# A hybrid decoder layer on eight cores: merged branches transposed inside the last branch's projection, norm weights applied by feature, one norm's row spread by TensorE, and matmuls of ones ahead of the first work

## The chip, the cores and the metric

The kernel runs on the 8 cores of one Trainium2 chip, two dies of four cores. All cores run one program on different data, and there is no exchange between them. The time is the device time of the slowest core, in microseconds (us). A core has TensorE (PE, with its weight loads shown as PEld), VectorE (DVE), ScalarE (ACT), GpSimd (POOL) and SyncE (SP), which here only issues transfers. Every engine runs its own list of instructions in order and waits on semaphores.

## The reference

One decoder layer on a (1, 512, 1024) float32 input. Three causal token mixers run on one normalised input, are merged by gates and projected; a SwiGLU feed-forward network follows.

```python
h = rmsnorm(x, norm_mix_pre)
(a_q, a_kc, a_vc, a_ks, a_vs, a_kw, a_vw, a_g,
 b_q, b_k, b_v, b_r, b_lr, c_q, c_k, c_v, mg) = split(h @ w_in)
o_a = nsa_mixer(...)      # compressed, selected and window attention
o_b = gla_mixer(...)      # gated linear attention
o_c = moba_mixer(...)     # block attention
g = sigmoid(mg)           # one gate per branch and feature
merged = g[0] * (o_a @ w_branch_a) + g[1] * (o_b @ w_branch_b) + g[2] * (o_c @ w_branch_c)
x = x + rmsnorm(merged @ w_out, norm_mix_post)
h = rmsnorm(x, norm_ffn_pre)
gate, up = split(h @ w_ffn_in)
x = x + rmsnorm((silu(gate) * up) @ w_ffn_out, norm_ffn_post)

# rmsnorm(v, w) = v * rsqrt(mean(v * v) + 1e-6) * w
```

## The kernel before

**Tiling.** Each core owns 64 of the 512 tokens (`OWN`). It computes keys and values of all the context that its tokens see, and everything else for its own 64 tokens alone. A row of 1024 features of 64 tokens lies as 128 partitions by 512: the left half of the features on partitions 0 to 63, the right half on 64 to 127.

**Weights.** They come in chunks of up to 128 x 1024 float32 (512 KB), in the order of `ORDER`: `av`, `kc`, `gk0`, `gk1`, `vc`, `ba`, `ks` and so on through the mixers, then `wb`, `wa`, `wc` (the branch projections), `wo` (the output projection), `fi0` to `fi5` (feed-forward in) and `fo` (out). SyncE issues one transfer for each chunk (`fetch`). It waits until the chunk that last used the buffer is consumed, and until the chunk `FLIGHT` places earlier has landed. TensorE works the chunks off in the same order (`chunk(c)`). The projections of all tokens use a split: ScalarE writes a high part of a chunk (`w_hi`), VectorE the low part (`w_lo`), and three matmuls replace one. Two pairs of such buffers exist.

**The head.** `av` is the first group: 3 chunks, 8 tiles of features. It needs the input (`xT`), its high and low part (`h_hi`, `h_lo`) and the split weights. The squares of the input are summed on ScalarE and VectorE, and folded on TensorE inside `kc` at its sixth tile. VectorE and GpSimd make the reciprocal root of it (`rstd`), then the rows that depend on it: `rb`, `av`, `lr`. `rank_rows()` on TensorE transposes `lr` and `rb`; it stands in the list inside group `gk0` behind its first tile. VectorE then copies `x_rstd_rows`, scales `kx`, splits the weights of `gk1`, scales `gkT`, and makes `zmin`. ScalarE takes `zmin` and the bank for `zln` (absolute value, exponential, logarithm) and after that makes `w_hi` of group `vc`.

**The end of the mixers.** VectorE adds the gated branches into `mrg`. For `wc` it does so by halves of 256 columns: behind chunk 2 of 4 and behind chunk 4. TensorE transposes `mrg` into `mrgT`, the stationary operand of `wo`: half 0 at the end of `wc`, behind two filler matmuls (`busy(2)`), half 1 behind the second chunk of `wo`. ScalarE copies each half out of PSUM (line 732). The first four chunks of `wo` need only half 0.

**The norms behind `wo`.** ScalarE squares the product (line 738), TensorE folds the sums, VectorE and GpSimd make the reciprocal root (lines 1081, 550). VectorE forms the residual times the next norm's weights directly (`xn`, line 1088, from `wboth` = `wpost` x `wfpre` and `xw` = `xo` x `wfpre`), TensorE transposes it behind three fillers (line 1450), and ScalarE copies it out to `h_own` (`h2s`, line 742), the stationary operand of `fi0`. In parallel VectorE forms the residual itself (`x1`, lines 1092 and 1094). GpSimd loads `wpost`, `wfpre`, `wfpost` (three norms' weights, each repeated over 64 rows, 256 KB) and `xo` when the scores of the third unit pair are out.

**The end.** Behind `fo` a square, a fold, the root and one VectorE step (line 1111) give the output. SyncE and ScalarE store one half each.

## Time and profile before

| | us |
|---|---|
| median of 3 timed runs | 293.9 |
| lowest and highest of them | 285.39, 303.62 |
| the profiled execution, time | 283.75 |
| its span on the slowest core (core 5) | 282.0 |
| spans of the eight cores | 279.9 to 282.0 |

| engine | busy us | share of the span |
|---|---|---|
| PE | 263.0 | 93% |
| DVE | 111.2 | 39% |
| ACT | 79.7 | 28% |
| POOL | 31.3 | 11% |

The page names 84.34 MB moved in the span, a mean of 299 GB/s. In the 40 slices of the span both PE and the transfer engines stand at eight or nine tenths nearly everywhere. In the two last slices the transfer engines fall to 5 and 1 tenths, and PE to 8 and 2. Of the chain that ended last, PE is 60% and "issue" 26%; since matmuls are pipelined, both are TensorE's work one instruction behind the other. DVE is 5% and DMA 3%.

A row of the timeline is: start, duration, engine, line, operation, what is written and read, the count merged into the row, and in brackets how long the engine had been idle and for whom. A float32 matmul shows as two instructions.

### The profile page before, as it was taken

Reading aid. Unit: us, or ns where it says so; the run is one execution under the profiler, and the core shown is the slowest. Engines: PE = TensorE matmul, PEld = TensorE weight load, DVE = VectorE, ACT = ScalarE, POOL = GpSimd, SP = SyncE. Lnnn points to the kernel's source line nnn. Section 1 sums busy time; section 2 is a strip of 40 time slices with the busy share of each in tenths; the row PEclk is TensorE's granted clock in tenths of the full one; section 3 lists DMA queues with packets and bytes.
Section 4 is the critical chain, followed back from the end, with each engine's and each line's share of the span. In section 5 each row is a group of like instructions: output and inputs, shape, how many; then the busy total and the mean of one; then the engine's idle time right before and its main releaser. Section 6 shows DMA issues by size and latency. Waiting matters only on the chain.

```text
span 282.0 us, 4503 instructions; the slowest of 8 cores (279.9 to 282.0 us)
## 1 busy us (share of the span) xinstructions
PE 263.0 (93%) x1722; PEld 170.5 (60%) x1722; DVE 111.2 (39%) x252; ACT 79.7 (28%) x146; POOL 31.3 (11%) x76
## 2 busy tenths in 40 slices
PE   0899899999998999999999989999999999999982
PEld 0898757667756988767588634546563333346641
DVE  1687754787655445214111287643422000000001
ACT  3592355040133142301521035552112311111000
POOL 0111953038000001000000000300000000000000
PEclk9999999999999999999999999999999999999997
DMA  5999999999999989999879999999999999999951
GB/s 88 328 319 326 307 343 256 300 269 318 311 315 332 347 261 294 333 332 339 307 261 271 324 318 314 257 284 352 326 354 339 343 291 321 329 348 347 344 178 37
DMA packets 24697, 84.34 MB, mean 299 GB/s; under 512 B 3000, under 2 KB 3514, under 8 KB 24674
## 3 DMA queue, kind: packets, MB, share of 16 engines
q1 hardware_dynamic: 23988, 81.99, 90.6%
q0 software_dynamic: 608, 1.94, 2.6%
q8 instruction: 14, 0.23, 0.4%
q10 hardware_dynamic: 80, 0.13, 0.1%
q14 instruction: 7, 0.06, 0.1%
HBM read 83.75 MB, written 0.30 MB: 298 GB/s over the span
## 4 chain that ended last, share of the span: by engine, by line
PE 60%; issue 26%; DVE 5%; DMA 3%; SPq 2%; ACT 1%; POOL 1%; POOLq 0%; DVEq 0%
PE bank L1119 57%; DMA xT<-x_features 3%; PE bank L1316 2%; SPq L446 1%; ACT probs L617 1%; DVE kx L891 1%; DVE ckT L882 1%; DVE probs L811 1%; SPq L450 0%; SPq L439 0%; POOL stat L550 0%; POOL stat L485 0%; ACT pT_even L625 0%; DVE probs L835 0%; DVE rb L859 0%
## 5 line engine op out<-in xcount | busy, mean ns | idle before, releaser
L1119 PE MATMUL bank<-w_raw,h_own 128*64 128x512 f32 (+2 forms) x368 | 76.0, 552 | 0.2 <-ACT h_own L742 0.2
L1119 PEld LDWEIGHTS bank<-w_raw,h_own 128*64 128x64 f32 x368 | 25.7, 136 | 38.2 <-issue 34.7
L1119 PE MATMUL bank<-h_hi,w_lo 128*128 128x512 f32 x80 | 32.0, 401 | 0.9 <-DVEq L894 0.6
L1119 PE MATMUL bank<-h_hi,w_hi 128*128 128x512 f32 x80 | 31.2, 390 | 0.0
L1119 PE MATMUL bank<-h_lo,w_hi 128*128 128x512 f32 x80 | 31.2, 390 | 0.0
L787 DVE TENSOR_TENSOR w_lo<-w_raw,w_hi 128x1024 fp32r<-128x1024 f32 (+2 forms) x16 | 20.1, 1258 | 27.4 <-ACT w_hi L583 27.3
L1119 PE MATMUL bank<-w_hi,h_lo 128*128 128x272 f32 (+1 forms) x64 | 23.2, 363 | 7.8 <-DVE w_lo L774 7.8
L1119 PE MATMUL bank<-w_lo,h_hi 128*128 128x272 f32 (+1 forms) x64 | 22.5, 352 | 0.0
L1119 PE MATMUL bank<-w_hi,h_hi 128*128 128x272 f32 (+1 forms) x64 | 22.5, 352 | 0.0
L1119 PE MATMUL bank<-w_raw,act 128*64 128x256 f32 x176 | 20.0, 381 | 1.4 <-DMA w_raw<-wpack 1.4
L1119 PEld LDWEIGHTS bank<-h_hi,w_lo 128*128 128x128 f32 x80 | 15.0, 188 | 7.2 <-issue 4.3
L583 ACT ACTIVATE w_hi<-w_raw 128x1024 fp32r<-128x1024 f32 (+2 forms) x16 | 16.3, 1019 | 10.1 <-PE bank L1119 9.8
L1119 PEld LDWEIGHTS bank<-w_hi,h_lo 128*128 128x128 f32 x64 | 12.9, 202 | 10.2 <-issue 9.0
L1119 PEld LDWEIGHTS bank<-w_raw,act 128*64 128x64 f32 x176 | 12.3, 137 | 8.7 <-DMA w_raw<-wpack 2.7
L1102 DVE TENSOR_TENSOR act<-silu,bank 128x256 f32<-128x256 f32 (+1 forms) x6 | 2.4, 400 | 37.5 <-ACT silu L753 37.5
L1119 PEld LDWEIGHTS bank<-h_hi,w_hi 128*128 128x128 f32 x80 | 15.0, 188 | 3.2
L1119 PEld LDWEIGHTS bank<-h_lo,w_hi 128*128 128x128 f32 x80 | 15.0, 188 | 2.9
L617 ACT ACTIVATE probs<-probs,stat 128x512 f32<-128x512 f32 x12 | 8.6, 716 | 24.2 <-DVE stat L816 24.2
L1119 PEld LDWEIGHTS bank<-w_lo,h_hi 128*128 128x128 f32 x64 | 13.0, 203 | 1.1
L1119 PEld LDWEIGHTS bank<-w_hi,h_hi 128*128 128x128 f32 x64 | 12.9, 201 | 1.3
L602 ACT ACTIVATE ev<-bank,stat 128x512 f32<-128x512 f32 (+1 forms) x7 | 4.6, 659 | 31.5 <-PE bank L1119 31.5
L550 POOL TENSOR_TENSOR stat<-stat,minus_half 128x1 f32<-128x1 f32 x3 | 1.7, 554 | 92.9 <-DVE stat L1106 60.2
(234 smaller groups left out, 346.4 us busy)
## 6 DMA issues: line engine op xcount, KB each, us to landing
w_raw<-wpack SPq DMA_DIRECT2D x142, 512.0 KB, 12.1
xT<-x_features SPq DMA_DIRECT2D x8, 256.0 KB, 7.6
w_raw<-x_tokens SPq DMA_DIRECT2D x4, 512.0 KB, 10.1
w_raw<-wpack SPq DMA_DIRECT2D x2, 420.0 KB, 16.8
skewed<-near_bias POOLq DMA_DIRECT2D x2, 384.0 KB, 9.4
w_raw<-wpack SPq DMA_DIRECT2D x3, 136.0 KB, 6.4
w_raw<-wpack SPq DMA_DIRECT2D x1, 408.0 KB, 7.3
shapes<-shapes SPq DMA_DIRECT2D x1, 400.0 KB, 10.6
```

Source lines behind the costliest of these rows:

```text
L446: sp.dma_start(xT[:, k, :], x_features[k * P:(k + 1) * P, :]).then_inc(x_in[k], 16)
L550: return pool.tensor_tensor(stat[:, dst:dst + 1], stat[:, src:src + 1], minus_half[:, 0:1], ALU.pow)
L583: sa.activation(split_of(c)[0][:, 0:n], raw[SLOT[c]][:, 0:n], ACT.Copy, scale=by).then_inc(w_hi, 1)
L602: sa.activation(ev[:, n % 2, 0:n_cols], single_bank(g)[:, 0:n_cols], ACT.Copy, scale=by).then_inc(ev_full, 1)
L617: sa.activation(probs[:, t % 4, :], probs[:, t % 4, :], ACT.Exp, bias=stat[:, 40 + t:41 + t], scale=-1.0, accum_out=stat[:, 52 + t:53 + t] ...
L787: ve.tensor_tensor(low[:, 0:n], raw[SLOT[c]][:, 0:n], high[:, 0:n].bitcast(F32), ALU.subtract).then_inc(w_lo, 1)
L811: ve.tensor_tensor_reduce(probs[:, t % 4, 0:NEAR_AT], bank[6 + y][:, 0:NEAR_AT], pads[:, 0:NEAR_AT], -1.0, 3e38, ALU.add, ALU.min, stat[:, ...
L882: ve.tensor_tensor(ckT[:, m, :], bank[m][:, :], rrow[:, :], ALU.mult).then_inc(ck_out, 1)
L891: ins = ve.tensor_tensor(kx[64 * odd:64 * odd + 64, int(end == "vc"), :, 32 * grp:32 * grp + 32], src, by, ALU.mult)
L1102: ve.tensor_tensor(act[:, 4 * f:4 * f + q, :], silu[:, f % 2, 0:q, :], by_tile(bank[3][:, 0:P * q])[:, 1], ALU.mult).then_inc(f_act, 1)
L1119: return te.matmul(out, lhs, rhs, start=start, stop=stop, skip_group_check=True)
L1316: last = te.transpose(bank[2 - y][:, P * kt:P * kt + P], probs[:, t % 4, P * kt:P * kt + P], ident)
```

## The change

Eight edits:

- `rank_rows()` stands behind the second tile of `gk0`, not the first.
- The transposes of `mrg` move forward by one chunk each: half 0 behind the third chunk of `wc`, half 1 behind the first of `wo`. The two fillers ahead of half 0 are gone.
- The weights `norm_ffn_pre` are no longer multiplied in ahead of the transposes. They come as a 128 x 8 tile, one column for each tile of features (`stat[:, 144:152]`), and VectorE multiplies them in as it copies the transposes out of PSUM. ScalarE's copy (line 742) is gone.
- VectorE writes the residual `x1` in the step that used to write `xn`, so `wboth`, `xw` and the three steps at lines 1092 and 1094 are gone.
- `norm_ffn_post` comes as a 2 x 512 row. A float32 matmul with two rows of ones spreads it to 128 x 512 behind the fold of the sums; ScalarE copies it to SBUF. Of the three fillers that stood there one is left.
- GpSimd's four transfers of 256 KB become two of 256 KB and two of 4 KB.
- Eight matmuls of ones, 128 x 256, stand ahead of `av`. They wait for a GpSimd memset alone.
- `FLIGHT` is 18, not 20.

```diff
-FLIGHT = 20
+FLIGHT = 18
@@ gpsimd
+            pool.memset(early_ones[:, :], 1.0).then_inc(zeros_ready, 1)
             pool.memset(ones[:, :], 1.0).then_inc(zeros_ready, 1)
...
-            for dst, src in ((wpost, rows_d[0]), (wfpre, rows_d[1]), (wfpost, rows_d[2]), (xo, x_own)):
+            pool.dma_start(row[:, :], row_d).then_inc(late_in, 16)
+            for dst, src in ((wpost, rows_d), (xo, x_own), (stat[:, 144:152], pre_d[:, KD:])):
@@ scalar
-                if end == "wc" or g == "wo" and kth == 1:
+                if (g, kth) in (("wc", 2), ("wo", 0)):
...
                 if end == "wo":
-                    for half in range(2):
-                        sa.wait_ge(n_full, half + 1)
-                        sa.activation(h2s[:, :, :].rearrange("p (a q) i -> p a q i", a=2)[:, :, 2 * half:2 * half + 2, :],
-                                      by_tile(bank[6 + half][:, 0:2 * P]), ACT.Copy).then_inc(h2_ready, 1)
                     sa.wait_ge(y_sq, 2)
-                    sa.wait_ge(x1_ready, 1)
+                    sa.wait_ge(n_ready, 2)
                     sa.activation(junk[:, :], x1[:, :], ACT.Square, accum_out=stat[:, 33:34]).then_inc(x1_sq, 1)
+                    sa.wait_ge(row_full, 1)
+                    sa.activation(wfpost[:, :], single_bank("wc")[:, :], ACT.Copy).then_inc(row_out, 1)
@@ vector
-                    ve.wait_ge(late_in, 64)
-                    ve.tensor_tensor(wboth[:, :], wpost[:, :], wfpre[:, :], ALU.mult).then_inc(rows_both, 1)
-                    ve.tensor_tensor(xw[:, :], xo[:, :], wfpre[:, :], ALU.mult).then_inc(rows_both, 1)
...
-                        ve.scalar_tensor_tensor(out=xn[:, cols], in0=xn[:, cols], scalar=stat[:, 31:32], in1=xw[:, cols],
+                        ve.scalar_tensor_tensor(out=x1[:, cols], in0=xn[:, cols], scalar=stat[:, 31:32], in1=xo[:, cols],
                                                 op0=ALU.mult, op1=ALU.add).then_inc(n_ready, 1)
-                    for h in range(2):
...
-                    ve.tensor_tensor(x1[:, :], x1[:, :], xo[:, :], ALU.add).then_inc(x1_ready, 1)
+                    weights = stat[:, 144:152].rearrange("p (a q) -> p a q", a=2)
+                    for half in range(2):
+                        ve.wait_ge(n_full, half + 1)
+                        ve.tensor_tensor(h2s[:, :, :].rearrange("p (a q) i -> p a q i", a=2)[:, :, 2 * half:2 * half + 2, :],
+                                         by_tile(bank[6 + half][:, 0:2 * P]),
+                                         weights[:, :, 2 * half:2 * half + 2].unsqueeze(3).broadcast_to([P, 2, 2, OWN]),
+                                         ALU.mult).then_inc(h2_ready, 1)
@@ tensor
-                        if g == "gk0" and k == 1:
+                        if g == "gk0" and k == 2:
                             rank_rows()
...
+            te.wait_ge(zeros_ready, 1)
+            for _ in range(8):
+                mm(bank[7][:, 0:256], early_ones[:, 0:P], early_ones[:, :], True, True)
...
-                if end == "wc" or g == "wo" and kth == 1:
+                if (g, kth) in (("wc", 2), ("wo", 0)):
 
                     half = int(g == "wo")
-                    busy(2) if end == "wc" else None
                     te.wait_ge(m_merged, half + 1)
...
                 if end == "wo":
-                    busy(3)
+
+                    te.wait_ge(late_in, 64)
+                    mm(single_bank("wc")[:, :], shapes[0:2, K_LEVEL:K_LEVEL + P], row[:, :], True, True).then_inc(row_full, 1)
+                    busy(1)
                     for q in range(4):
                         te.wait_ge(n_ready, q // 2 + 1)
-                        ins = te.transpose(bank[6 + q // 2][:, P * (q % 2):P * (q % 2) + P], xn[:, P * q:P * q + P], ident)
+                        ins = te.transpose(bank[6 + q // 2][:, P * (q % 2):P * (q % 2) + P], x1[:, P * q:P * q + P], ident)
```

**TensorE around the end of `wc`, before.** `oc` marks chunks of `wc`, `mrgT` chunks of `wo` (four rows' worth each), `shapes,mrg` a transpose, `shapes` alone a filler.

```order
728 L1119 MATMUL bank<-w_raw_134,oc 64x256 [waits oc_ready,w_in17]
729 L1119 MATMUL bank<-w_raw_134,oc 64x256 x3
730 L1119 MATMUL bank<-shapes 128x256 x2
731 L1443 MATMUL bank<-shapes,mrg 128x128 [waits m_merged]
732 L1443 MATMUL bank<-shapes,mrg 128x128
733 L1119 MATMUL bank<-w_raw_135,mrgT 64x256 [waits m_ready,w_in18]
734 L1119 MATMUL bank<-w_raw_135,mrgT 64x256 x3
735 L1119 MATMUL bank<-w_raw_150,mrgT 64x256 [waits m_ready,w_in19]
736 L1119 MATMUL bank<-w_raw_150,mrgT 64x256 x3
737 L1443 MATMUL bank<-shapes,mrg 128x128 [waits m_merged]
738 L1443 MATMUL bank<-shapes,mrg 128x128
```

The same place of the changed kernel:

```order
728 L1116 MATMUL bank<-w_raw_132,oc 64x256 [waits oc_ready,w_in4]
729 L1116 MATMUL bank<-w_raw_132,oc 64x256 x3
730 L1444 MATMUL bank<-shapes,mrg 128x128 [waits m_merged]
731 L1444 MATMUL bank<-shapes,mrg 128x128
732 L1116 MATMUL bank<-w_raw_133,oc 64x256 [waits oc_ready,w_in5]
733 L1116 MATMUL bank<-w_raw_133,oc 64x256 x3
734 L1116 MATMUL bank<-w_raw_134,mrgT 64x256 [waits m_ready,w_in6]
735 L1116 MATMUL bank<-w_raw_134,mrgT 64x256 x3
736 L1444 MATMUL bank<-shapes,mrg 128x128 [waits m_merged]
737 L1444 MATMUL bank<-shapes,mrg 128x128
738 L1116 MATMUL bank<-w_raw_149,mrgT 64x256 [waits m_ready,w_in7]
```

Each pair of transposes now has a chunk of real work between it and the chunk that reads its copy, and the fillers are gone.

**TensorE at the rank rows, before.** The rows `h_hi,w_lo` to `h_hi,w_hi` are the three matmuls of one tile; the tile at 123 is the first of `gk0`.

```order
123 L1119 MATMUL bank<-h_hi,w_lo 128x512 [waits w_lo,w_hi]
124 L1119 MATMUL bank<-h_lo,w_hi 128x512
125 L1119 MATMUL bank<-h_hi,w_hi 128x512
126 L1119 MATMUL bank<-stat,shapes 128x1 [waits x_ms,lr_ready,av_out,lr_zero,rb_ready,shapes_in]
127 L1136 MATMUL bank<-shapes,lr 48x128 x4
128 L1138 MATMUL bank<-shapes,rb 128x128 x4
129 L1119 MATMUL bank<-h_hi,w_lo 128x512
```

In the changed kernel the numbers are two higher from the matmuls of ones ahead:

```order
125 L1116 MATMUL bank<-h_hi,w_lo 128x512 [waits w_lo,w_hi]
126 L1116 MATMUL bank<-h_lo,w_hi 128x512
127 L1116 MATMUL bank<-h_hi,w_hi 128x512
128 L1116 MATMUL bank<-h_hi,w_lo 128x512
129 L1116 MATMUL bank<-h_lo,w_hi 128x512
130 L1116 MATMUL bank<-h_hi,w_hi 128x512
131 L1116 MATMUL bank<-stat,shapes 128x1 [waits x_ms,lr_ready,av_out,lr_zero,rb_ready,shapes_in]
132 L1133 MATMUL bank<-shapes,lr 48x128 x4
133 L1135 MATMUL bank<-shapes,rb 128x128 x4
```

Three matmuls moved ahead of the one that waits for `lr`.

**VectorE behind `wo`, before**, from the last sum of `mrg` on:

```order
226 L1070 TENSOR_TENSOR wpost_wfpre<-wpost,wfpre 128x512 [waits late_in]
227 L1071 TENSOR_TENSOR x_own_wfpre<-x_own,wfpre 128x512
228 L1075 TENSOR_TENSOR xn<-bank,wpost_wfpre 128x256 [waits rows_both,y_sq]
229 L1081 TENSOR_SCALAR stat<-bank 128x1 [waits y_fold,dve_chain]
230 L1083 TENSOR_TENSOR xn<-bank,wpost_wfpre 128x256 [waits y_sq]
231 L1088 SCALAR_TENSOR_TENSOR xn<-xn,stat,x_own_wfpre 128x256 [waits y_rstd,dve_chain]
232 L1088 SCALAR_TENSOR_TENSOR xn<-xn,stat,x_own_wfpre 128x256
233 L1092 SCALAR_TENSOR_TENSOR x_122<-bank,stat,wpost 128x256
234 L1092 SCALAR_TENSOR_TENSOR x_122<-bank,stat,wpost 128x256 [waits dve_chain]
235 L1094 TENSOR_TENSOR x_122<-x_122,x_own 128x512 [waits dve_chain]
```

And in the changed kernel:

```order
226 L1069 TENSOR_TENSOR xn<-bank,wpost 128x256 [waits late_in,y_sq]
227 L1076 TENSOR_SCALAR stat<-bank 128x1 [waits y_fold,dve_chain]
228 L1078 TENSOR_TENSOR xn<-bank,wpost 128x256 [waits y_sq]
229 L1083 SCALAR_TENSOR_TENSOR x_123<-xn,stat,x_own 128x256 [waits y_rstd,dve_chain]
230 L1083 SCALAR_TENSOR_TENSOR x_123<-xn,stat,x_own 128x256
231 L1088 TENSOR_TENSOR h_own<-bank,stat 128x2x128 [waits n_full] x2
```

Five VectorE steps are gone and two, the copies out of PSUM with the weights, have come from ScalarE.

## Rows read from the trace of the kernel before

**Rows 1.** Spans of the cores: span, mean granted clock.
```profile
core 2: 281.5 us, clock 0.998
core 5: 282.0 us, clock 0.994
```

**Rows 2.** Stretches: stretch, length, busy by engine, PE clock, DMA share, GB/s.
```profile
139.50:143.00 3.50, 3.50 (x17) 2.90 (x16) 1.23 (x1) 0.28 (x1) 0.00 (x0) 1.00 0.42 135
143.00:270.00 127.00, 125.10 (x834) 66.86 (x834) 35.31 (x119) 30.01 (x67) 3.35 (x6) 1.00 0.99 322
```

**Rows 3.** Timeline of core 5, TensorE's last weight chunk.
```profile
274.98 1.08 PE L1119 MATMUL bank<-w_raw,act 128*64 128x256 f32 x8 [0.15 <-DMA w_raw<-wpack]
```

**Rows 4.** Who waited for weight chunks on core 5: us, times, longest.
```profile
  PE bank L1119: 1.4, 3
```

**Rows 5.** Timeline of core 5, the head.
```profile
7.77 0.57 PE L1119 MATMUL bank<-w_hi,h_lo 128*128 128x272 f32 x1 [7.77 <-DVE w_lo L774]
...
12.07 0.43 PE L1119 MATMUL bank<-w_hi,h_hi 128*128 128x272 f32 x1
...
12.76 0.29 PE L1119 MATMUL bank<-w_hi,h_lo 128*128 128x272 f32 x1
...
20.96 1.22 DVE L787 TENSOR_TENSOR w_lo<-w_raw,w_hi 128x1024 fp32r<-128x1024 f32 x1 [0.48 <-ACT w_hi L583]
...
22.33 0.47 PE L1119 MATMUL bank<-h_hi,w_lo 128*128 128x512 f32 x1
```

**Rows 6.** Timeline of core 5, the rank rows.
```profile
29.92 0.23 DVE L864 TENSOR_SCALAR lr<-bank,stat 128x32 f32<-128x32 f32 x1
...
30.40 0.35 PE L1119 MATMUL bank<-stat,shapes 64*128 64x1 f32 x2 [0.75 <-DVE lr L864]
...
31.78 0.69 DVE L869 COPY x_rstd_rows<-bank 128x512 f32<-128x512 f32 x1 [1.63 <-PE bank L1138]
```

**Rows 7.** Timeline of core 5, from `zln` to the first matmul of `vc`.
```profile
38.92 0.69 ACT L660 ACTIVATE zln<-bank,small 128x512 f32<-128x512 f32 x1 [0.60 <-DVE zmin L899]
...
44.06 1.22 DVE L787 TENSOR_TENSOR w_lo<-w_raw,w_hi 128x1024 fp32r<-128x1024 f32 x1 [4.51 <-ACT w_hi L583]
...
45.38 0.47 PE L1119 MATMUL bank<-h_hi,w_lo 128*128 128x512 f32 x1 [0.27 <-issue]
```

**Rows 8.** Timeline of core 5, from `wc` into `wo`.
```profile
195.68 3.62 PE L1119 MATMUL bank<-w_raw,oc 128*64 128x256 f32 x32
...
198.15 0.42 DVE L1064 TENSOR_TENSOR mrg<-mrg,mtmp 128x256 f32<-128x256 f32 x1
...
199.35 0.42 DVE L1060 SCALAR_TENSOR_TENSOR mtmp<-sig,bank 128x256 f32<-128x256 f32 x1 [0.78 <-PE bank L1119]
...
201.14 1.95 PE L1119 MATMUL bank<-w_raw,mrgT 128*64 128x256 f32 x16 [0.56 <-ACT mrgT L732]
...
203.02 0.44 PE L1443 MATMUL bank<-shapes,mrg 128*128 128x128 f32 x2
```

**Rows 9.** Timeline of core 5, from `wo` into `fi0`.
```profile
209.62 1.54 PE L1119 MATMUL bank<-shapes 128*128 128x256 f32 x6
...
210.80 0.88 DVE L1088 SCALAR_TENSOR_TENSOR xn<-xn,stat,x_own_wfpre 128x256 f32<-128x256 f32 x2 [0.44 <-POOL stat L550]
...
211.81 0.78 ACT L742 ACTIVATE h_own<-bank 128x256 f32<-128x256 f32 x2 [2.50 <-PE bank L1450]
...
212.34 3.65 PE L1119 MATMUL bank<-w_raw,h_own 128*64 128x512 f32 x16 [0.17 <-ACT h_own L742]
```

**Rows 10.** DMA issues: destination, source, issuer, count, size, us to landing.
```profile
wfpre<-norm_rows POOLq DMA_DIRECT2D x1, 256.0 KB, 7.4
wfpost<-norm_rows POOLq DMA_DIRECT2D x1, 256.0 KB, 9.2
```

**Rows 11.** Weight chunks on core 5, issue to landing.
```profile
DMA to landing us min/median/max: 4.0/11.9/20.6
```

**Rows 12.** Timeline of core 5, two matmuls with 512 columns, the second spread.
```profile
36.46 1.13 PE L1119 MATMUL bank<-lrT,small 16*128 16x512 f32 x4
```

50 lines of the change are left out of this document (24 added, 26 removed).

## The prediction

> **What bounds the kernel now.** I read the spans of the cores first. Core 5 is the slowest at 282.0 us, core 2 has 281.5 [rows 1]. The profiled execution took 283.75, so 1.75 us lie around the span. The median of the timed runs shown is 293.9 and their lowest is 285.39. They spread over 18 us, many times what the change can do, so the sum is made on 283.75.
>
> Next comes the table of stretches. From 143 to 270 us the transfer engines are busy 0.99 of the time at 322 GB/s, and in the same stretch PE is busy 125.10 of 127.00 us [rows 2]. Both are full, so the question is which one the other waits for. The waits say that PE waited for weight chunks only 3 times on core 5, 1.4 us in all [rows 4], and the last of them is directly ahead of the last chunk, which starts at 274.98 [rows 3]. So PE sets the pace almost everywhere, and transfers catch it at the very end. The last place where the transfers had spare time is 139.5 to 143 (share 0.42) [rows 2]: there buffers were not free, because PE and the splits had not consumed them. Behind it the stream runs without a gap.
>
> This gives two sums. PE's path gets shorter by whatever its own stalls lose. The stream's end moves by what moves its restart at 143, plus the bytes that it no longer carries. Core 5 ends by the later of the two.
>
> **The matmuls of ones.** In the head a 272-column matmul takes 0.43 us at 12.07 and 0.29 at 12.76 [rows 5]: PE starts at its half rate (1.2 GHz) and comes to 2.4 GHz some 4.5 us after its first instruction at 7.77. The ones can start once a memset is done, at about 1.2 us. A filler of 256 columns takes 1.54/3 = 0.51 us at the full rate [rows 9], about 1.03 at half. With the rate doubled after 4.5 us that is 4.4 slow and 3.6 fast ones, until about 7.5, ahead of 7.77. The real work then runs fast at once, and `av` ends up to 1 us earlier. But `kc` cannot start before its low split, which ends at 20.96 + 1.22 = 22.18, and PE started it at 22.33 [rows 5]. The split follows ScalarE, which does not wait for PE there. So 0.15 us of the gain is left. The rest goes into a wait for `w_lo` ahead of `kc`.
>
> The Trainium skill's page TensorE: Matmul & The Clock Gate, Part 1, says that the array's default is the half rate, that activity releases it, and that idleness brings it back. The trace agrees on the first two (0.43, then 0.29).
>
> **Rank rows one tile later.** PE was idle 0.75 us for `lr` and started at 30.40; `lr` was done at 29.92 + 0.23 = 30.15 [rows 6]. A tile is three matmuls of about 0.23, so 0.68 us of real work fills the wait. PE gains that. However, the rank rows themselves do not come earlier: they still need `lr`, so they start at about 30.3 instead of 30.4. Behind them VectorE starts at 31.78 [rows 6] and works without a pause up to `zmin`; ScalarE was idle 0.60 us for it ahead of 38.92 [rows 7]. Then ScalarE is busy until it has split `vc`, VectorE follows at 44.06 and ends at 45.28, and PE starts `vc` at 45.38, after 0.27 idle [rows 7]. So the chain through VectorE and ScalarE already sets the start of `vc`. It moves by about 0.1 us, PE arrives about 0.8 us earlier and waits. What is late next is `w_lo` of `vc`. Both head edits together: **-0.1 us**, at most -1.0 if I misread this chain, at least 0.
>
> **The transposes of `mrg`.** The four chunks of `wc` start at 195.68 and take 0.9 us each (3.62/4), so real work stops at about 199.25 and resumes at 201.14 [rows 8]. Then 1.88 us for two chunks of `wo`, and transposes of 0.44 at 203.02. New: the third chunk of `wc` ends at 198.4; half 0 is summed at 198.15 + 0.42 = 198.57; transposes from 198.7 to 199.1; the fourth chunk to 200.0; the first chunk of `wo` to 200.95. ScalarE's copy of half 0 (about 0.4) lies beside the fourth chunk. VectorE starts half 1 at 200.1 and needs two steps of 0.42 and their hand-over, until 200.97. So PE waits 0.15, transposes until 201.5, and ends the second chunk of `wo` at 202.45, where it used to be at 203.4. **-1.0 us**. Bounds: if both new waits are nothing, -1.4; if each is 0.4 us, -0.6. Fillers cover nothing else here.
>
> **Behind `wo`.** The chain is fold, root, VectorE (0.88 for two halves at 210.80), transposes, copy out (0.78/2 = 0.39 on ScalarE), PE at 212.34 [rows 9]. Only the copy changes engine. VectorE takes 0.42 for 256 columns [rows 8], so +0.03. It is free at 211.68, before the first transposes end. The matmul that spreads the row costs 1.13/2 = 0.57 [rows 12] and a filler 0.51: 1.1 us against 1.54 for three fillers, so it ends before the transposes can start. If it cost double it would still end about then. ScalarE's square and its 0.7 us copy of the row lie under the 3.65 us of `fi0`. The removed VectorE steps were not waited for. I take 0, between +0.3 and -0.1.
>
> **Transfers.** Two of the four repeated rows go, 2 x 256 KB, or 0.524 MB; the 8 KB in their place are nothing. They were issued inside the full stretch and landed in 7.4 and 9.2 us [rows 10]. At 322 GB/s [rows 2] that is 0.524/0.322 = **1.6 us** of the stream. It could be nothing if they only filled holes; up to 2.5 if such small rows cost more than their bytes.
>
> The Trainium skill's page DMA: Bandwidth & Descriptors, Bandwidth, puts the limit of HBM for a core at about 358 GB/s with both cores of a domain streaming. An estimate by that page is 1.5 us, and the row's 322 makes it 1.6.
>
> `FLIGHT` at 18 allows 18 chunks in flight. At 322 GB/s they take 18 x 0.524/0.322 = 29 us, and no chunk needed more than 20.6 [rows 11]. It never binds.
>
> **The sum.** PE's path: -0.1 - 1.0 + 0 = -1.1. The stream's end: -0.1 - 1.6 = -1.7. On core 5 the wait of 1.4 shrinks by the difference, to 0.8, and the core ends 1.7 earlier, at 280.3. Core 2, which hardly waits for transfers, ends 1.1 earlier, at 280.4, and is now the slowest. So the span goes from 282.0 to 280.4, and the time to 283.75 - 1.6 = 282.15.
>
> **Rivals.**
>
> *A: the head's gain stays.* If `vc` does not wait (its 0.27 idle was issue and not the split, and ScalarE's work moves with PE), PE keeps 0.15 + 0.75 = 0.9 instead of 0.1. The stream's restart at 143 moves too. Then 283.75 - 2.4 = 281.3. For it: "issue" stands beside that 0.27. Against: the split ended 0.1 us ahead of PE's start [rows 7].
>
> *B: the bytes don't matter.* The removed transfers only delayed chunks that had slack. Then on core 5 the stream ends 0.1 earlier, PE gains 1.1 and waits 1.0 more: 283.6, no change. For it: PE waits only 1.4 us in all. Against: share 0.99 over 127 us.
>
> *C: the ones run into the real work.* If PE stays at the half rate all through the ones, eight take 8 x 1.03 = 8.2 us, until 9.4, and the real work starts 1.65 late with the rate still at half. `kc` then starts 1.5 late, and all behind it; with -1.1 on PE the time is 283.75 + 0.5 = 284.3. It decides as soon as the ones end after about 8.8, since the head has 0.9 us to give once it is fast. Against: the rate doubled after 4.5 us [rows 5].
>
> *D: the rate falls where fillers went.* 4.5 us at half rate, as in the head, cost about 2 us. In `wo` and `fi0` that would make 283.75 - 1.6 + 2 = 284.2. Against: the longest new idle is some 0.7 us ahead of the transposes behind `wo`, and the idle of 0.75 at 30.40 [rows 6] did not slow what followed (a 512-column matmul takes 0.47 at 22.33 and 0.47 at 45.38 [rows 5, 7]). The Trainium skill's page TensorE: Matmul & The Clock Gate, Part 1, speaks for D, in that idleness brings the half rate back; its own time here would be these 284.2.
>
> **Numbers.** Main case 62%, A 14%, B 11%, C 5%, D 4%, and 4% for something unseen. A measurement of this kernel can tell about 2% from no change, which is 5.7 us. No case here reaches it; the unseen ones, and the spread of the runs, do: 5% faster, 90% within 2%, 5% slower. The predicted time is 282.2. The cases reach from 280.6 (A with all bounds) to 284.3. The timed runs shown never went below 285.39 for a kernel whose profile says 283.75, and their median is ten higher, so the upper end goes further, to 291. Of the cases alone the range would be 280.6 to 284.5.
>
> **What the profile would show.** Right: the ones end before 7.8 and `av` runs at 0.29 from its start; PE waits for `w_lo` ahead of `kc` and about 1 us ahead of `vc`; the start of `vc` is within 0.2 of 45.38; `wc` to the third chunk of `wo` is 1.0 shorter; waits for chunks on core 5 fall below 1.4. Wrong: `vc` starts at 44.6 (A); the waits for chunks grow to 2 or more (B); matmuls of 0.43 behind 9 us (C), or a granted clock under 1 around 212 (D).

## The result, and the profile after

| | before | after |
|---|---|---|
| median of 20 timed runs, us | 294.21 | 285.12 |
| lowest of them | 285.39 | 283.78 |
| profiled execution, time | 283.75 | 285.57 |
| its span on the slowest core | 282.0 (core 5) | 283.7 (core 3) |
| ratio after / before | | 0.9962 [0.9945, 0.9978] |

The ratio compares only runs in which no die was slowed by a lower clock; the medians above also hold slowed runs, which is why they lie 9 us apart. At the 286 us of before, 0.9962 is 1.1 us less, with an interval from 0.6 to 1.6. The sum had said 1.6, the upper end of that interval. The profiled execution of before, on which the sum was made, was 1.6 us faster than the lowest of the 20 timed runs; that of after lies among its runs. So the two pages must not be subtracted. What can be compared is how long the same piece of work takes in both.

The spans of the cores of after, the view of [rows 1]:

```profile
core 0: 282.2 us, clock 0.993
core 1: 280.2 us, clock 0.993
core 2: 280.0 us, clock 0.992
core 3: 283.7 us, clock 0.998
core 4: 280.4 us, clock 0.992
core 5: 282.2 us, clock 0.997
core 6: 279.5 us, clock 0.998
core 7: 282.6 us, clock 0.995
```

Core 2, at 281.5 before, is now among the early ones, and core 3 is the last. Cores 1, 2 and 4 are among those with the lowest clock, and still end early. Both facts are taken up below.

**Head, core 5.** TensorE's timeline; the answers to [rows 5 to 7]:

```profile
1.11 5.15 PE L1116 MATMUL bank<-early_ones 128*128 128x256 f32 x16 [1.11 <-POOL minus_half L475]
8.49 0.36 PE L1116 MATMUL bank<-w_hi,h_lo 128*128 128x272 f32 x1 [2.23 <-DVE w_lo L773]
...
12.07 0.29 PE L1116 MATMUL bank<-w_hi,h_lo 128*128 128x272 f32 x1
...
23.29 0.47 PE L1116 MATMUL bank<-h_hi,w_lo 128*128 128x512 f32 x1 [0.53 <-DVE w_lo L786]
...
31.38 0.35 PE L1116 MATMUL bank<-stat,shapes 64*128 64x1 f32 x2
...
46.36 0.47 PE L1116 MATMUL bank<-h_hi,w_lo 128*128 128x512 f32 x1 [0.94 <-issue]
```

The ones end at 6.26, `av` runs at 0.29 us a matmul from its second one on, where it began with matmuls of 0.43, and `kc` waits 0.53 us for its low split. The rank rows no longer wait for `lr` (0.75 before), and `vc` waits 0.94 where it waited 0.27. ScalarE and VectorE in the same stretch:

```profile
39.90 0.69 ACT L661 ACTIVATE zln<-bank,small 128x512 f32<-128x512 f32 x1 [1.28 <-DVE zmin L898]
...
45.04 1.23 DVE L786 TENSOR_TENSOR w_lo<-w_raw,w_hi 128x1024 fp32r<-128x1024 f32 x1 [4.51 <-ACT w_hi L584]
```

From the start of the rank rows to the start of the split of `vc` it is 13.66 us on core 5 in both kernels (44.06 - 30.40 and 45.04 - 31.38). The wait only changed its place.

**From `wc` to `fi0`, core 1.** The answers to [rows 8, 9]:

```profile
195.09 2.76 PE L1116 MATMUL bank<-w_raw,oc 128*64 128x256 f32 x24
...
198.09 0.44 PE L1444 MATMUL bank<-shapes,mrg 128*128 128x128 f32 x2 [0.24 <-DVEq L1065]
198.46 1.08 PE L1116 MATMUL bank<-w_raw,oc 128*64 128x256 f32 x8
199.37 1.03 PE L1116 MATMUL bank<-w_raw,mrgT 128*64 128x256 f32 x8
200.58 0.44 PE L1444 MATMUL bank<-shapes,mrg 128*128 128x128 f32 x2 [0.18 <-DVEq L1065]
...
207.68 0.50 PE L1116 MATMUL bank<-stat,shapes 128*128 128x1 f32 x4
208.11 1.12 PE L1116 MATMUL bank<-wfpost_row,shapes 2*128 2x512 f32 x2
209.16 0.70 PE L1116 MATMUL bank<-shapes 128*128 128x256 f32 x2
209.76 0.83 PE L1454 MATMUL bank<-shapes,x 128*128 128x128 f32 x4
210.81 5.35 PE L1116 MATMUL bank<-w_raw,h_own 128*64 128x512 f32 x16 [0.21 <-DVE h_own L1088]
```

The start of `wc` to the start of `fi0` took 212.34 - 195.68 = 16.66 us and takes 15.72 now, on every core. The fold behind `wo`, 207.68 here, stood on core 5 of before at

```profile
209.26 0.50 PE L1119 MATMUL bank<-stat,shapes 128*128 128x1 f32 x4
```

The last row of after is the surprise: the first four chunks of `fi0` take 5.35 us where they took 3.65 [rows 9]. Core 1 in slices of 1 us; the figure ahead of the last two is TensorE's granted clock:

```profile
210.00:211.00 1.00, 0.79 (x6) 0.43 (x6) 0.86 (x3) 0.81 (x3) 0.00 (x0) 1.00 1.00 360
211.00:212.00 1.00, 1.00 (x4) 0.31 (x3) 0.06 (x1) 0.40 (x1) 0.00 (x0) 0.62 1.08 332
212.00:213.00 1.00, 1.00 (x5) 0.33 (x3) 0.00 (x0) 0.00 (x0) 0.00 (x0) 0.50 0.95 315
213.00:214.00 1.00, 1.00 (x6) 0.45 (x4) 0.00 (x0) 0.00 (x0) 0.00 (x0) 0.50 1.14 348
214.00:215.00 1.00, 1.00 (x6) 0.30 (x4) 0.00 (x0) 0.00 (x0) 0.00 (x0) 0.67 0.79 287
```

The granted clock fell from 1.00 to 0.50 (from 2.4 to 1.2 GHz) and came back, with no idle of TensorE over 0.24 us from the start of `wc` on. The same happened on cores 2 and 4. On no core of before is the clock below 1.00 there. It costs 5.35 - 3.65 = 1.7 us on such a core.

**Chunks.** On core 3 PE waited for weight chunks 7 times, as the waits say, and the timeline shows the longest of them and the last chunk; the answers to [rows 3, 4]:

```profile
PE bank L1116 <- DMA w_raw<-wpack: 2.8, 7, 1.2
```

```profile
272.91 1.08 PE L1116 MATMUL bank<-w_raw,act 128*64 128x256 f32 x8 [1.20 <-DMA w_raw<-wpack]
...
276.71 1.08 PE L1116 MATMUL bank<-w_raw,act 128*64 128x256 f32 x8 [0.19 <-DMA w_raw<-wpack]
```

The four slowest cores are those that wait longest for chunks: 1.6, 2.8, 1.4 and 1.4 us on cores 0, 3, 5 and 7, and 0.4 us on core 6. Cores 1, 2 and 4, slowed by their clock, wait for none. In the table of stretches of core 3 the transfer engines were still busy 0.98 of the time, at 315 GB/s:

```profile
143.00:270.00 127.00, 124.70 (x824) 65.11 (x822) 33.23 (x116) 29.65 (x66) 3.38 (x6) 1.00 0.98 315
```

### The profile page after: what moved, and what is told of

Same layout as the page of the kernel before. It is cut to its first block, busy times and chain, and to the rows that moved or that the text cites. A ratio compares the mean times of both kernels' runs of the same rounds, so it can differ in the third digit from the quotient of the medians.

```text
span 283.7 us, 4524 instructions; the slowest of 8 cores (279.5 to 283.7 us)
## 1 busy us (share of the span) xinstructions
PE 267.8 (94%) x1732; PEld 171.6 (60%) x1732; DVE 109.1 (38%) x249; ACT 79.5 (28%) x145; POOL 31.4 (11%) x77
## 3 DMA queue, kind: packets, MB, share of 16 engines
q0 software_dynamic: 512, 1.42, 2.2%
## 4 chain that ended last, share of the span: by engine, by line
PE 62%; issue 23%; DVE 6%; DMA 3%; SPq 2%; ACT 2%; POOLq 0%; POOL 0%; DVEq 0%; ACTq 0%
PE bank L1116 59%; DMA xT<-x_features 3%; PE bank L1314 2%; SPq L445 1%; DVE kx L890 1%; ACT probs L618 1%; DVE ckT L881 1%; DVE probs L810 1%; DVE h_lo L842 1%; SPq L449 0%; DVE w_lo L786 0%; SPq L438 0%; ACT pT_even L626 0%; DVE probs L834 0%; ACT w_hi L584 0%
## 5 line engine op out<-in xcount | busy, mean ns | idle before, releaser
L1116 PE MATMUL bank<-w_hi,h_lo 128*128 128x272 f32 (+1 forms) x64 | 22.2, 348 | 2.2 <-DVE w_lo L773 2.0
L1116 PE MATMUL bank<-w_raw,act 128*64 128x256 f32 x176 | 21.0, 384 | 2.8 <-DMA w_raw<-wpack 2.8
L1116 PE MATMUL bank<-w_hi,h_hi 128*128 128x272 f32 (+1 forms) x64 | 21.7, 339 | 0.0
L1116 PE MATMUL bank<-w_lo,h_hi 128*128 128x272 f32 (+1 forms) x64 | 21.7, 339 | 0.0
L1116 PEld LDWEIGHTS bank<-w_hi,h_lo 128*128 128x128 f32 x64 | 12.0, 188 | 5.2 <-issue 2.6
L1116 PEld LDWEIGHTS bank<-w_hi,h_hi 128*128 128x128 f32 x64 | 12.0, 188 | 1.3
L1116 PEld LDWEIGHTS bank<-w_lo,h_hi 128*128 128x128 f32 x64 | 12.0, 188 | 1.2
```

The lines of the kernel that those rows point to most:

```text
L1116: return te.matmul(out, lhs, rhs, start=start, stop=stop, skip_group_check=True)
```

## The theories

Three things are at work, and each got its experiments.

- **The stream.** Theory S: the slowest core ends by its stream of chunks as soon as its own path is short, so the bytes taken out are needed for the gain. Theory P: PE's path alone sets the time.
- **The clock.** Theory D: the thinned work of the array ahead of `fi0` lets the clock fall. Later D splits: theory H says that the matmul with only two rows counts for little; theory N, that the number of full matmuls decides, or the stretch as such.
- **The head.** The chain theory: `kc` and `vc` start when their splits are done, whatever PE does before. Its rival is that the head's gain stays.

The kernels were compared in five groups of runs, each with its own runs of before. Groups 4 and 5 ran on one chip, the others on three more, so each row below is the difference to before in its own group. "Slowest" is the slowest core, "mean" the mean of the eight, with the standard error of the first. In group 1 cores 0 and 1 ran at a mean granted clock of about 0.9 in nearly all runs of every kernel, so there only cores 2 to 7 are compared. In groups 4 and 5 the cores of every kernel had a mean clock of about 0.966. The mean core's difference has a standard error of 0.1 to 0.3 us.

| group | kernel | slowest - before, us | mean - before, us | ratio |
|---|---|---|---|---|
| 1 | bytes_back | +0.46 ± 0.28 | -0.07 | |
| 1 | late_transposes | -0.33 ± 0.37 | -0.52 | |
| 1 | less_stream | -1.09 ± 0.44 | -1.07 | |
| 1 | wpost_row | -0.10 ± 0.53 | -0.18 | |
| 2 | after_again | -0.85 ± 0.21 | -0.92 | 0.9969 [0.9950, 0.9988] |
| 2 | three_fillers | -0.65 ± 0.26 | -0.84 | 0.9970 [0.9947, 0.9994] |
| 2 | less_stream_three_fillers | -2.10 ± 0.18 | -1.45 | 0.9923 [0.9894, 0.9951] |
| 2 | wpost_row_three_fillers | -0.50 ± 0.22 | -0.20 | 0.9984 [0.9963, 1.0005] |
| 3 | bytes_back_again | -0.04 ± 0.35 | +0.05 | 0.9995 [0.9962, 1.0028] |
| 3 | bytes_double | +2.76 ± 0.60 | +1.94 | 1.0086 [1.0052, 1.0120] |
| 3 | head_back | -1.39 ± 0.24 | -0.84 | 0.9957 [0.9937, 0.9978] |
| 3 | two_fillers | -1.27 ± 0.27 | -1.18 | 0.9965 [0.9944, 0.9985] |
| 4 | after_third | -1.05 ± 0.32 | -1.22 | 0.9960 [0.9933, 0.9987] |
| 4 | two_fillers_again | -0.95 ± 0.40 | -1.16 | 0.9976 [0.9949, 1.0002] |
| 4 | row_tall | -1.12 ± 0.25 | -1.27 | 0.9964 [0.9948, 0.9980] |
| 4 | row_dense | -1.87 ± 0.27 | -1.54 | 0.9937 [0.9918, 0.9956] |
| 5 | row_tall_again | -1.79 ± 0.39 | -1.42 | 0.9941 [0.9909, 0.9973] |
| 5 | row_dense_again | -2.15 ± 0.30 | -1.94 | 0.9930 [0.9908, 0.9953] |

## Experiments on the stream

**bytes_back** and **bytes_back_again**: after, with two unused loads of 256 KB where the two removed rows were loaded. **bytes_double**: four of them.

```
-for dst, src in ((wpost, rows_d), (xo, x_own), ...):
+for dst, src in ((wpost, rows_d), (spare0, rows_d), (spare1, rows_d), (xo, x_own), ...):
...
+for dst in (spare0, spare1):        # bytes_double only
+    pool.dma_start(dst[:, :], rows_d)   # behind the first two, when they have landed
```

> The changed kernel with two more transfers of 256 KB beside the others at the end of the mixers, into tiles that nothing reads, so 0.524 MB are back in the stream. Theory S (the slowest core ends by its stream of weights): the stream ends 0.524/0.322 = 1.6 us later, the time is 1.6 us above the changed kernel's 284.9, about 286.5, and waits for weight chunks grow on every core. Theory P (TensorE's path sets the time): no change, 284.9.

> The kernel after with two loads of 256 KB that nobody uses, issued where the two removed rows were loaded: only the bytes are back (0.524 MB), PE's program is that of the kernel after. Theory S (the slowest core's end is decided by its stream of chunks as soon as its own path is short): the slowest core comes back to that of the kernel before on the same chip, within 0.4 us, and PE waits for chunks on most cores in the profile. That would put the bytes at 1.0 to 1.6 us of the slowest core. Theory P (only PE's path decides): the slowest core stays 0.9 us below that of before, as in the kernel after.

> The same with four such loads (1.05 MB more than the kernel after). A dose of twice the size. Theory S: at 322 GB/s each further 0.524 MB moves the stream's end by 1.6 us, now in full, since PE waits for it already: the slowest core ends 1.0 to 1.8 us after that of the kernel before. Theory P: no more than 0.3 us over the kernel with two loads.

With the bytes back the whole gain is gone: -0.04 and +0.46 for the slowest core, while PE's program is that of after, and `wc` to `fi0` takes the 15.72 us of after. Against the -0.85 to -1.05 of after the 0.524 MB are worth 0.8 to 1.5 us of the slowest core, each of these with an error of 0.4. The next 0.524 MB cost 2.8 ± 0.7 more (1.9 on the mean core), no less than the 1.6 us that they take at 322 GB/s. In the profile of bytes_double PE waited for chunks on every core, 0.7 to 3.0 us by the waits, and on core 7, the slowest at 287.9:

```profile
PE bank L1121 <- DMA w_raw<-wpack: 3.0, 5, 1.6
```

That core's 287.9 us are not the stream alone. Its rank rows began at 33.59, where the other seven began between 29.09 and 32.40. And behind its waits for chunks the clock fell to 0.50 at 277.9, so that its last 24 matmul instructions took 4.50 us, where 24 of that shape took 2.76 on core 1 of after. What the groups of timed runs show stands: theory S holds, at about the size that the bytes give.

**late_transposes**: after, with the transposes of `mrg` and their two fillers where before had them; the bytes stay out.

```
-                if (g, kth) in (("wc", 2), ("wo", 0)):
+                if end == "wc" or g == "wo" and kth == 1:
+                    busy(2) if end == "wc" else None
```

> The changed kernel with the transposes of mrg and their two fillers back at the old places. Theory S: TensorE needs 0.9 us more from wc to fi0, the waits for chunks shrink by as much on the cores that have them, and the time stays within 0.4 us of 284.9. Theory P: 0.9 us slower, 285.8.

It keeps -0.33 ± 0.37 of the slowest core and -0.52 ± 0.15 of the mean core, and no core of the compared six waited for a chunk. So the slowest core gains little by the bytes without the transposes: the slack in the stream stays unused, since PE is not there to take it. bytes_back has the shorter path without the bytes, and its slowest core gives nothing. Both together give 0.85 to 1.1. This is what two level bounds would do, of which both have to be lowered. That the bytes are needed is shown; that the transposes are is shown less firmly, as group 1 had no run of after and -0.33 ± 0.37 does not exclude most of the gain.

**less_stream**: after, with the chunks of `fi1` to `fi3` fetched by half; these projections are computed from wrong weights.

```
+w = 512 if CHUNKS[c][0] in ("fi1", "fi2", "fi3") and ... else width(c)
-sp.dma_start(raw[s][:, 0:width(c)], wpack[...][:, 0:width(c)])
+sp.dma_start(raw[s][:, 0:w], wpack[...][:, 0:w])
```

> The changed kernel with only the first half of the chunks of fi1, fi2 and fi3 fetched (where the buffer already holds an older chunk), some 5 to 6 MB less; TensorE's work is as before, on wrong numbers. Theory S: no core waits for chunks any more, and the slowest core falls to what TensorE alone needs, a span of 280 to 281 and a time of about 282. Theory P: no change, 284.9.

No core waited for a chunk. The slowest core came only to -1.09; in its profile the clock fell on four cores of six, which may be why. The same with three fillers is below.

**wpost_row**: after, with the weights of the mixer's norm also fetched as one row (0.25 MB less) and spread by a matmul behind `wo`'s first chunk.

```
+                    if g == "wo":
+                        mm(single_bank("wa")[:, :], shapes[0:2, K_LEVEL:K_LEVEL + P], row2[:, :], True, True)
```

> The changed kernel with norm_mix_post brought in the same way as norm_ffn_post: a 2 x 512 row, spread by a matmul behind the first chunk of wo, so 0.25 MB less in the stream and 0.45 us more on TensorE. Theory S: 0.262/0.322 = 0.8 us faster, 284.1. Theory P: 0.4 us slower, 285.3.

It gained nothing (-0.10 ± 0.53). No core waited for chunks, but `wc` to `fi0` took 16.77 us instead of 15.72: the matmul lies bare on PE's path. The timeline of the later kernel with the same edit, core 3, shows it directly behind the transposes:

```profile
199.58 0.44 PE L1450 MATMUL bank<-shapes,mrg 128*128 128x128 f32 x2 [0.17 <-DVEq L1069]
199.95 1.12 PE L1121 MATMUL bank<-wpost_row,shapes 2*128 2x512 f32 x2
201.00 3.24 PE L1121 MATMUL bank<-w_raw,mrgT 128*64 128x256 f32 x28
```

A row spread by PE delays nothing only where PE would wait anyway, as it would behind `wo`.

## Experiments on the clock

**after_again** and **after_third** are the kernel after once more, as controls.

> The kernel after, once more, as the reference for the three runs beside it. Theory D (the granted clock falls where fillers went): in this profile too some of the eight cores, two to four, show a granted clock of about 0.83 in 207:217 us and 5.3 us instead of 3.65 for fi0's first four chunks, and from fi0 to the fold of the last norm they take 63.3 us where a core without chunk waits and with a full clock takes 61.6. Theory S (the slowest core ends by its stream of chunks): those cores have fewer chunk waits than the ones whose clock held. Rival (the fall was an accident of one profile): all eight cores show 1.00 in 207:217.

> The kernel after as the control on this chip, one filler behind the matmul that spreads the row. So far in kernels with that one filler the clock fell in 207:217 on 14 of 66 profiled cores, and with two or three fillers on none of 32. Theory D (too little work of the array ahead of fi0): here 1 to 3 cores of eight. Slowest core 0.8 to 1.2 us below that of before on this chip.

In after_again the clock fell on one core (core 2) where two to four were expected, in after_third on three. With the first profile and the seven others that have one filler behind the two-row matmul, that is 17 of 74 profiled cores; cores 0 and 1 are left out in the three profiles of group 1 in which they ran at 0.9. So it was no accident. An estimate of its cost is 1.7 x 17/74 = 0.39 us of the mean core; the share went from none of 8 cores to 4 of 6.

The traces also show which cores fell. On 16 of the 17 the fall began between 0.06 us before and 0.43 us after the first matmul of `fi0`. In after it was 0.43 us after on core 1, 0.03 after on core 2 and 0.06 before on core 4. Within one core the changes between 1.00 and 0.50 come only at evenly spaced times, counted from its first rise (on core 1 of after that rise is at 6.44, and the falls at 211.24 and 279.51), and these times lie elsewhere on each core. Of the 74 cores, 16 had one of their times in that span, and all 16 fell. The only other fall, on core 4 of after_third, came 1.51 us before `fi0`, out of a stretch at 0.81. So it depends on where `fi0` begins between those times whether a core falls.

**three_fillers**, **two_fillers** and **two_fillers_again** put fillers back behind the two-row matmul.

```
 mm(single_bank("wc")[:, :], shapes[0:2, K_LEVEL:K_LEVEL + P], row[:, :], True, True)
-busy(1)
+busy(3)        # two_fillers: busy(2)
```

> The kernel after with three fillers instead of one behind the matmul that spreads the row, about 1.0 us more dense work ahead of the transposes of h2, inside the wait that PE has there anyway. Theory D: the granted clock is 1.00 in 207:217 on all eight cores and fi0's first four chunks take 3.65 us on each. fi0 may start up to 0.5 us later if the third filler runs past VectorE's first half. Theory S: the mean core gains some 0.4 to 0.6 us (1.7 us on each core whose clock fell), but cores that come earlier to the end wait for their chunks there, so the slowest core ends within 0.5 us of that of the kernel after beside it. Theory P (PE's path sets the slowest core): the slowest core gains 1 us or more.

> The kernel after with two fillers behind the matmul that spreads the row, between the kernel after (one) and the one with three. From the waits of those: three fillers moved fi0 by 0.74 us for 1.02 us of fillers, so 0.28 us of them were covered, and the second alone should move fi0 by 0.23 (wc to fi0 15.95 us). Theory D (thinned work makes the clock fall): it falls on fewer cores than with one filler (11 of 48 profiled cores in undisturbed state so far) and could still fall on one. Rival (it takes the third): two cores of eight fall. The time is that of the kernel after within 0.4 us either way.

> Two fillers behind that matmul, beside the kernel after on one chip. wc to fi0 takes 16.03 us instead of 15.72 (0.31 more on every core), and the 1.7 us that a fallen clock costs on a fifth of the cores (0.36 on the mean core) are gone. So theory D: no core falls, the mean core is within 0.2 us of that of the kernel after, the slowest 0 to 0.6 us earlier. Rival (the second filler only costs): both 0.3 us later.

Three fillers held the clock on all eight cores, two in the first run as well. But three_fillers gained nothing over after_again: its slowest core is 0.21 ± 0.29 and its mean core 0.07 ± 0.12 us later, where a gain of 0.4 to 0.6 on the mean core was expected. Its `fi0` starts 0.74 us later, which took about what the clock gave back. TensorE's timeline of two_fillers, core 5:

```profile
208.14 1.12 PE L1116 MATMUL bank<-wfpost_row,shapes 2*128 2x512 f32 x2
209.19 1.13 PE L1116 MATMUL bank<-shapes 128*128 128x256 f32 x4
210.16 0.60 PE L1454 MATMUL bank<-shapes,x 128*128 128x128 f32 x4
211.15 3.65 PE L1116 MATMUL bank<-w_raw,h_own 128*64 128x512 f32 x16 [0.39 <-DVE h_own L1088]
```

`fi0` is back at 3.65 us, for a start 0.31 later (`wc` to `fi0` 16.03); three fillers delay it by 0.74 (16.46). The wait ahead of `fi0` is longer here (0.39), and the clock still holds: idleness does not explain the fall. In the time two fillers show little: the mean core gained 1.18 where head_back, with one filler and the old head, gained 0.84 in the same group, and the slowest core did not gain over it (-1.27 and -1.39). In two_fillers_again, in group 4, two of eight cores did fall, as against three of after_third, and the mean was the same (-1.16 and -1.22). Both fell out of a stretch at 0.81. So two fillers are not safe everywhere, and the expectation for it failed.

**less_stream_three_fillers** and **wpost_row_three_fillers** are the two kernels above with `busy(3)`.

> The kernel after with half-width fetches for the chunks of fi1 to fi3 (those chunks fetch only their first half, so the output is not the reference's) and with the three fillers. The stream is out of the way, so PE's own path stands alone. The same with one filler ended its slowest core of 2 to 7 at 281.05 us on another occasion, with the clock fallen on four cores. Theory D: no core falls, so each of its cores from fi0 to fold takes 61.6 us, and the slowest core ends 1.2 to 1.7 us before that of the one-filler kernel, at 279.3 to 279.9. Rival (the fall costs nothing there): 281.0 again.

> The kernel after with the weights of the mixer's norm fetched as one row and spread by a matmul behind wo's first chunk (0.25 MB of the stream gone, one matmul and one wait more on PE) and with the three fillers. Theory S: fewer bytes let the stream end 0.8 us earlier (0.262 MB at 322 GB/s), and no clock falls, so the slowest core ends 0.5 to 1.2 us before that of the kernel after beside it. The kernel with the row and one filler gained nothing that could be told. Theory P: the added matmul costs its 0.5 to 1.0 us ahead of wo's second chunk on every core, and with a full clock the result is within 0.3 us of the three-filler kernel without the row.

With the stream out of the way and the clock held, the slowest core came to -2.10 ± 0.18, against -0.85 for after in the same group, although its own path is 0.74 us longer than that of after. The closer comparison is three_fillers, which differs from it in the bytes alone: 1.46 ± 0.26 us on the slowest core and 0.60 ± 0.09 on the mean core. So after this change too the slowest core pays that much for its chunks; theory S again. The slowest core of less_stream_three_fillers stood at 280.42, half a microsecond above what was expected. Against less_stream with one filler (-1.09, in another group and on six cores) it is 1.0 ± 0.5 faster, the way that a held clock would make it. The row version with three fillers missed the expectation of theory S: -0.50 against -0.85 for after. Beside three_fillers its mean core is 0.6 us later: `wc` to `fi0` takes 17.52 us instead of 16.46, and the 0.25 MB do not pay for that. Its slowest core is within 0.3 us of that of three_fillers, as theory P had said. On none of these two kernels' 16 cores did the clock fall behind `wo`.

**row_tall** and **row_dense** ask what it is in the stretch that lets the clock fall. In row_tall the spreading matmul works on 128 rows, 126 of them zeros, with the same result. In row_dense a matmul of that shape without the block of zeros stands in its place, the identity against the kernel's tables of constants, and the last norm is multiplied by wrong weights. Both have one filler, as after.

```
-row = at(78, "wfpost_row", [2, D // 2])
+row = at(78, "wfpost_row", [P, D // 2])        # row_tall: cleared by GpSimd, rows 0 and 1 loaded
-mm(..., shapes[0:2, K_LEVEL:K_LEVEL + P], row[:, :], True, True)
+mm(..., shapes[:, K_LEVEL:K_LEVEL + P], row[:, :], True, True)
+mm(..., ident, shapes[:, 0:512], True, True)        # row_dense, in its place
```

> The kernel after with one filler, but the matmul that spreads the row works on all 128 rows: the row's tile is cleared and its two rows are loaded into it, the other 126 rows are zeros, the level masks stand opposite them; the result and the time of the matmul are the same. Two theories of why the clock falls. Theory H (the spreading matmul has two rows only, and counts for little): with 128 rows, zeros or not, no core falls. Theory N (the number of dense fillers alone, or the values): 1 to 3 cores of eight fall as in the kernel after.

> The kernel after with one filler, and in the place of the matmul that spreads the row one of the same shape and time on 128 rows of real numbers (the identity against the shape tables), so that the last norm is multiplied by wrong weights and the output is not the reference's. Theory H (two rows count for little) and the rival by values (zeros count for little): no core falls. Theory N (the stretch as such, whatever its matmuls hold): 1 to 3 cores of eight fall.

> The kernel with the spreading matmul on 128 rows (126 of them zeros), once more. Theory H (a matmul with two rows counts for little): again no core shows a clock of 0.50 behind wo; where the two-row matmul stands with one filler, 17 of 74 profiled cores showed it. On a chip whose cores run at the full clock the mean core is then 0.2 to 0.5 us below that of the kernel after (which stood 0.92 below before). Rival (the earlier run was luck, or zeros count for little): one core or more falls.

> The same place with a matmul of 128 rows of real numbers (wrong weights for the last norm, so the output is not the reference's), once more. Theory H: no core falls, mean core as in the kernel with zeros within 0.2 us. Rival by values: this one holds its clock on all cores and the one with zeros does not. Rival N: both show one core of eight or more.

None of the 32 profiled cores fell, row_tall's 16 nor row_dense's 16, with the program's order that of after and its times nearly so. But by the finding above most of them were never put to the test. Three of row_tall's cores had one of their times in the span around the start of `fi0` in which 16 of 16 fell: core 4 and core 7 of the first run (0.26 us after and 0.01 before) and core 0 of the second (0.24 after). All three held. Of row_dense's cores none had, so its 16 say little. Core 0 of row_tall_again, whose `fi0` starts at 211.78, from 211 to 214:

```profile
211.00:212.00 1.00, 0.79 (x6) 0.43 (x6) 0.86 (x3) 0.83 (x3) 0.00 (x0) 1.00 1.05 295
212.00:213.00 1.00, 1.00 (x6) 0.35 (x4) 0.03 (x1) 0.38 (x1) 0.00 (x0) 1.00 0.91 324
213.00:214.00 1.00, 1.00 (x8) 0.40 (x6) 0.00 (x0) 0.00 (x0) 0.00 (x0) 1.00 1.03 397
```

Its busy shares from 211 to 212 are, but for one of 0.02, those of core 1 of after from 210 to 211, whose clock then fell. So theory H holds as far as three cores against 16 can carry it: the same matmul on 128 rows kept the clock, and 126 rows of zeros were enough. Whether real numbers do more is not tested. Nor is the height alone the matter, since three fillers kept the clock beside the two-row matmul too. The chip of groups 4 and 5 had a granted clock of 0.81 in some stretches, on each kernel. A fall can follow such a stretch directly, as on core 4 of after_third from 210 to 214:

```profile
210.00:211.00 1.00, 1.00 (x4) 0.39 (x3) 0.49 (x2) 0.00 (x0) 0.50 (x1) 0.81 1.02 336
211.00:212.00 1.00, 1.00 (x3) 0.51 (x3) 0.82 (x2) 0.00 (x0) 0.06 (x1) 0.75 0.98 299
212.00:213.00 1.00, 1.00 (x5) 0.66 (x3) 0.31 (x2) 0.85 (x3) 0.00 (x0) 0.50 0.96 356
213.00:214.00 1.00, 0.82 (x3) 0.33 (x4) 0.60 (x2) 0.36 (x1) 0.00 (x0) 0.50 0.87 320
```

row_tall computes what the reference asks, and keeps the early `fi0`. Yet its time is not told apart from that of after in group 4 (ratios 0.9964 and 0.9960 to before), where after lost up to 1.7 us on each of three cores of its profile. row_dense is faster than row_tall by 0.75 ± 0.33 us on the slowest core in group 4 and 0.36 ± 0.41 in group 5; this stays open.

## Experiment on the head

**head_back**: after without the matmuls of ones, and with the rank rows behind the first tile of `gk0` again. (The expectation says the second tile of `av`; the edit is the one shown.)

```
-            te.wait_ge(zeros_ready, 1)
-            for _ in range(8):
-                mm(bank[7][:, 0:256], early_ones[:, 0:P], early_ones[:, :], True, True)
...
-                        if g == "gk0" and k == 2:
+                        if g == "gk0" and k == 1:
```

> The kernel after with both edits of the head undone: no matmuls of ones, rank rows behind the second tile of av. The chain theory (kc waits for the landed and split chunk, vc for the split behind zmin): the first matmuls of av run at half rate again, but from the rank rows to vc's last low split it is 13.6 to 13.7 us as in both kernels, kc starts on the mean of the eight cores within 0.3 us of the kernels with the ones, and the mean core stays within 0.2 us of the kernel after. Rival (the head's gain stays): the mean core is 0.5 to 0.9 us later than that of the kernel after, that is at about the mean core of before.

TensorE's timeline of core 5:

```profile
9.05 0.57 PE L1116 MATMUL bank<-w_hi,h_lo 128*128 128x272 f32 x1 [9.05 <-DVE w_lo L773]
...
14.63 0.43 PE L1116 MATMUL bank<-w_hi,h_lo 128*128 128x272 f32 x1
15.25 0.29 PE L1116 MATMUL bank<-w_hi,h_lo 128*128 128x272 f32 x1
...
23.95 0.40 PE L1116 MATMUL bank<-h_hi,w_lo 128*128 128x512 f32 x1
```

`av` runs at 0.43 for 6 us again, and `kc` starts without a wait. From the rank rows to the split of `vc` it took 13.60 to 13.66 us on the eight cores, as in both kernels. The mean core is at -0.84 and after_again, in another group, at -0.92; the slowest core is even better than that of after. So the head is worth 0.1 us or nothing, but no kernel after ran in the group of head_back. Beside it stands only two_fillers, whose mean core is 0.34 ± 0.16 lower and which differs in the fillers too. Over the first two profiles and those of groups 1 to 3 the rank rows start at 30.57 on the mean of 96 cores with the ones and at 30.81 on 16 without, with a spread of 1.0 from core to core, so a gain of up to some 0.2 us cannot be excluded.

The ones do not keep the clock everywhere either. On 8 of the 144 cores profiled with them it fell again, between 9.9 and 19.6 us. On core 3 of after_again, for one, TensorE had stood idle for 4.88 us, and `av` then began at 0.43 us a matmul. The rank rows of these eight cores began between 31.25 and 33.88, all of them later than the mean of 30.57.

The spread of the starts goes far to decide which core is the slowest. Two cores of three_fillers, core 2 (283.3 us) and then core 7 (278.4), ScalarE's timeline:

```profile
5.90 0.72 ACT L635 ACTIVATE h_hi<-xT,stat 128x512 fp32r<-128x512 f32 x1 [3.88 <-DMA xT<-x_features]
...
16.38 0.72 ACT L635 ACTIVATE h_hi<-xT,stat 128x512 fp32r<-128x512 f32 x1 [3.42 <-DMA xT<-x_features]
```

```profile
4.51 0.72 ACT L635 ACTIVATE h_hi<-xT,stat 128x512 fp32r<-128x512 f32 x1 [2.49 <-DMA xT<-x_features]
...
12.50 0.72 ACT L635 ACTIVATE h_hi<-xT,stat 128x512 fp32r<-128x512 f32 x1 [0.48 <-DMA xT<-x_features]
```

The step that waits for a slab of the input runs 4 us later on core 2, its rank rows start at 33.88 instead of 29.18, and its span is 4.9 us longer. Both then take 243.6 and 243.3 us to the last norm's fold. In these profiles the rank rows start between 28.9 and 33.9, on other cores each time.

## Why the prediction was right or wrong

Two steps failed. The first is the base: the sum was made on 283.75 us, one execution below every timed run, so its 282.2 lies below all 20 runs (the range holds their median). The second is the term "behind `wo`, 0": it left out what the thinned work did to the clock, 1.7 us on a core whose clock fell. The way the gain comes about, a shorter path of PE and fewer bytes together, was right. Its size was forecast at 1.6 us and measured at 1.1, from 0.6 to 1.6. The interval reaches the forecast, so that the gain fell short, and that the clock is why, is likely but not shown.

- **The base.** The sum was made on an execution of 283.75 us and the lowest timed run was 285.39. The text kept this for the upper end of the range alone. It had to be in the number: 285.4 to 286.6, where the nine lowest of the 20 runs of before lie, less 1.6 is 283.8 to 285.0. Against the 293.9 that was the median of the runs shown, 282.2 is 11.7 us less, of which the change was 1.6. In group 2 before had its median at 284.12 and after at 283.64.
- **The head, -0.1.** Right on nearly all points: the ones ended at 6.3, ahead of the first real work, `kc` and `vc` waited for their splits, and rank rows to `vc` stayed at 13.66 us. That the real work then runs fast at once failed on the 8 of 144 cores above. Rival A fell, with head_back: the mean core should have lost 0.5 to 0.9 us against after, and lost 0.1 (in another group). The sign "`vc` within 0.2 us of 45.38" was badly chosen: on core 5 it came at 46.36, because its input landed 1 us later, and only the distance to the rank rows can be compared.
- **The transposes, -1.0.** From the start of `wc` to the fold behind `wo` it took (core 5 of before) 209.26 - 195.68 = 13.58 us and now takes (core 1 of after) 207.68 - 195.09 = 12.59, which is -0.99. The two new waits were 0.24 and 0.18 us against 0.15 forecast.
- **Behind `wo`, 0.** Right for the order: the spreading matmul and one filler end before the transposes, and the fold to `fi0` takes 3.13 us instead of 3.08. Wrong for what follows: "the rate falls where fillers went", rival D, had 4%, and came true on 17 of 74 cores, at 1.7 us on nearly every one. The argument against it was that no new idle was longer than 0.7 us and that 0.75 us of idle at 30.40 had slowed nothing. It looked at idleness alone. What let the clock fall was a busy stretch with a matmul of two rows and one filler, and it held with a longer idle in two_fillers. The Trainium skill's page TensorE: Matmul & The Clock Gate, Part 1, says that idleness brings the half rate back; the head agrees, where the clock fell behind idle stretches such as the 4.88 us of after_again. At `fi0` the clock fell while PE was 0.79 to 1.00 busy, so the runs go further than that sentence, and they decide.
- **The bytes, -1.6 of the stream.** Right in kind, and rival B fell: with the bytes back the gain was gone. Per 0.524 MB it was 0.8 to 1.5 us of the slowest core on one side of before and 1.9 to 2.8 on the other. The chunks landed within at most 22.0 us, under the 29 us that 18 of them take, so `FLIGHT` had no reason to bind. But the waits for chunks on core 5 stayed at 1.4, where 0.8 was forecast, and core 3 had 2.8; on both the clock had held. Which core waits, and how long, differed from profile to profile, so a step worked out for "core 5" and "core 2" was worked out for two cores that the next execution did not have.
- **The end as the later of two bounds.** Right as far as the runs tell, and the main finding: on the slowest core PE's part gives nothing without the bytes (bytes_back), the bytes without the transposes 0.33 ± 0.37 (late_transposes), both together 0.85 to 1.1.

Put together for the mean core: -0.94 for `wc` to `fi0`, up to -0.2 in the head, +0.39 for the clock, and the rest of the -0.92 from the shorter waits for chunks. Without the clock's share it would be -1.3, near the forecast. This last step is argued from the profiles; row_tall, the kernel that could show it, did not run where the stream matters, and on the chip that it shared with after the difference was 0.05 us on the mean core.

## To carry to other kernels

- Where transfers and TensorE are both full, ask of each edit which of the two bounds it moves. Where they stand level, an edit that moves one may be worth nothing by itself, as in bytes_back.
- If fillers are thinned, look at the granted clock behind them on all cores. The matmul of two rows took as long as one of 128 (1.12 and 1.10 us) and did not stand in for the fillers that it replaced; on 128 rows, padded with zeros, it did on the three cores that tested it.
- Compare pieces of the program between marks (split to split, first chunk to fold), on several cores, and take the base of a forecast from the timed runs: the start of the work varied here by 5 us with the landing of the input, four times what the change was worth.

## What the runs showed of the hardware

- TensorE's granted clock can fall from 2.4 to 1.2 GHz for 3 to 4 us in a stretch without idle over 0.24 us. It did so on 17 of 74 cores where a 2-row matmul of 1.12 us and one filler stood in that stretch, and on 16 of them within 0.06 us before to 0.43 us after the start of `fi0`. With the same matmul on 128 rows, 126 of them zeros, it fell on none of 16, three of which had one of the times of their clock in that span.
- On each core the changes between the two levels lie at evenly spaced times, so the same program falls on one core and not on the next.
- The same program met three kinds of clock behind 100 us: 1.00 but for the falls behind `wo` (groups 2 and 3, and one late fall in bytes_double), 0.81 in stretches on all cores (groups 4 and 5), and 0.81 from about 105 to 267 us on cores 0 and 1 only (three profiles of group 1). The Trainium skill's page TensorE: Matmul & The Clock Gate, Part 1, names 13/16 as the limit that a die takes on once three of its cores run dense matmuls; 0.81 is that level, and groups 2 and 3 show that eight dense cores need not meet it.
- With a mean clock of about 0.966 no core of the profiled kernels waited for a chunk: a slower clock hides the stream.
- The step that waits for one slab of the input ran 4 us apart on two cores in one execution (12.50 and 16.38).
